# One joint stage for attention, GLU products, conv and the sample's value pass in a hybrid decoder layer

### Which function is being tuned?

```python
u = rms_norm(h, g_norm)
z = u @ w_in                                  # 2048 -> 7168
q, k, v, gate_a, cu, gate_c = split(z)        # 4 x 1024, 2048, 1024
q, k = partial_rope(q), partial_rope(k)       # 8 heads, 2 maps of 64, 16 of them rotated
p = softmax(mask(q @ k.T / 8))                # a sample reads 128 pages of 128 cached keys
a = p[map 0] - lam * p[map 1]
o_att = rms_norm(a @ v, g_subln) * 0.8 * silu(gate_a)
g = ca * sigmoid(cb)                          # GLU, 1024 channels
c = causal_dwconv(concat(hist, g), w_dw, b_dw)            # 31 taps a channel
o_conv = (silu(layer_norm(c)) @ w_pw) * silu(gate_c)
h = h + concat(o_att, o_conv) @ w_out
h = h + sigmoid(rms_norm(h, g_ple) @ w_pg) * (p_l @ w_ple)
y = rms_norm(h, g_final)
```

### What does the change do?

The barriers behind the first and the second stage go. gate_c moves ahead of the values and through DRAM, as gate_a does. GLU products, conv and the sample's value pass move into the attention stage, where a static list gives each step at most two of them on PE. Attention now runs in 192 pieces of a row (one map of one unit) of up to 1,024 keys, in two score slots of two banks. The maps are no longer combined ahead of the transposes: each goes through transposes and value products by itself, a column of ones beside the values gives the sum of the exponentials, and POOL combines the two results. DVE takes all eight conv tiles, its taps spread over the pieces by the number of keys, and the GLU multiplication; ACT keeps the sigmoid. The norm and the pointwise product of the conv group come behind attention. x and y lie in DRAM so that a partition's part of a block is contiguous, and the last stage's x is loaded without a barrier before it. The norms of the context tokens stand later in the order of the first stage.

```diff
-    DVE_TILES, PE_TILES = (0, 1, 2, 3, 4), (5, 6, 7)
...
+def attention_pieces():
+
+    rows, pieces = [], []
+    for r in range(128):
+        qt, h, m = r // 16, r // 2 % 8, r % 2
         nctx = 256 * (qt // 2 + 1)
         n = nctx + 256 * (qt // 2) + 128 * (qt % 2 + 1)
-        maps = []
-        for m in range(2):
-            nb = -(-n // 512)
-            banks = [(at + k) % 4 for k in range(nb)]
-            at = (at + nb) % 4
-            pieces, k = [], 0
-            while k < nb:
-                w = 2 if k + 1 < nb and banks[k] != 3 and (k + 2 <= nb) else 1
-                c0 = 512 * k
-                pieces.append((banks[k], c0, min(512 * w, n - c0)))
-                k += w
-            maps.append((n, nctx, banks, pieces))
-        rows.append(maps)
-    return rows
+        mine = []
+        for c0 in range(0, n, 1024):
+            mine.append(len(pieces))
+            pieces.append((r, c0, min(1024, n - c0)))
+        rows.append((qt, h, m, n, nctx, mine))
+    return rows, pieces
...
+        for n in range(14, 21):
+            pool_keys(30 + 5 * (n - 14), min(64, 35 + 5 * (n - 14)))
             pool_slab(n)
...
+    DVE_TILES, POOL_TILES = (0, 1, 2, 3, 4, 5, 6, 7), ()
...
+    def extra_products():
+
+        glu = [("glu", oc, k, ab) for oc in range(8) for k in range(3) for ab in range(2)]
+        val = [("val", i) for i in range(32)]
+        steps, number = [], {}
+        ng = nv = 0
+        for s in range(LAST):
+            mine = [("mx",), ("peak",)] + glu[0:4] if s == 0 else []
+            ng = 4 if s == 0 else ng
+            if s - 10 in BATCH:
+                mine.append(("turn", BATCH[s - 10]))
+            while ng < 48 and (len(mine) < 2 or s == 0) and 4 + 44 * share(s) / 0.62 >= ng:
+                mine.append(glu[ng])
+                ng += 1
+            while nv < 32 and len(mine) < 2 and s > 0 and 32 * (share(s) - 0.05) / 0.91 >= nv:
+                mine.append(val[nv])
+                nv += 1
+            for i in mine:
+                number[i] = len(number)
+            steps.append(mine)
+        assert ng == 48 and nv == 32
+        return steps, number
...
+    def tap_steps(tiles, a, b):
+
+        taps = [(oc, j) for oc in tiles for j in range(32)]
+        out, n = [], 0
+        for s in range(LAST):
+            mine = []
+            while n < len(taps) and (share(s + 1) - a) / (b - a) * len(taps) > n:
+                mine.append(taps[n])
+                n += 1
+            out.append(mine)
+        assert n == len(taps)
+        return out
+
+    DVE_TAPS, POOL_TAPS = tap_steps(DVE_TILES, 0.09, 0.98), tap_steps(POOL_TILES, 0.17, 0.97)
...
+        elif j < 31:
+            eng.wait_ge(*done.at("tap", oc, j - 1))
+            eng.scalar_tensor_tensor(out=av, in0=gT[:, oc, :, j:j + 256], scalar=wdw[:, oc, j:j + 1], in1=av, op0=ALU.mult,
+                                     op1=ALU.add).then_inc(*done.mark("tap", oc, j))
...
+    def pe_scores(s):
+        r, c0, w = PIECES[s]
+        qt, h, m, n, nctx, _ = ROWS[r]
+        if s >= 2:
+            pe.wait_ge(*ac.at("exp", s - 2))
...
+    def pe_turn(k):
+        r, c0, w = PIECES[k]
+        pe.wait_ge(*ac.at("exp", k))
+        if k >= 1:
+            pe.wait_ge(*ac.at("aT", k - 1))
+        for j in range(w // 128):
+            ins = pe.transpose(turn_view[:, j, :], pb[r % 3][:, c0 + j * 128:c0 + (j + 1) * 128], identb[:])
+        ins.then_inc(*mm.mark("T", k))
...
+            ins = pe.matmul(ps[:, 5, m * 129:(m + 1) * 129], aT[k % 2][:, j, :], vb[:, kb, h, :], start=(key == 0), stop=(key == n - 128))
+        ins.then_inc(*mm.mark("PV", k))
...
+    def pe_att():
+        pe.wait_ge(*ac.at("ev", GV + 67))
+        for i in EXTRA[0]:
+            pe_extra(i)
+        pe.wait_ge(*o_in.at("q"))
+        pe.wait_ge(*rot_in.at(3))
+        for s in range(LAST):
+            if s < NP:
+                pe_scores(s)
+            if 2 <= s < NP + 2:
+                pe_turn(s - 2)
+            if s > 0:
+                for i in EXTRA[s]:
+                    pe_extra(i)
+            if 3 <= s < NP + 3:
+                pe_values(s - 3)
...
+    def act_exp(r):
+        for s in ROWS[r][5]:
+            c0, w = PIECES[s][1:]
+            act.wait_ge(*vd.at("nm", r))
+            if r >= 3:
+                act.wait_ge(*mm.at("T", ROWS[r - 3][5][-1]))
+            act_step(("exp", s), pb[r % 3][:, c0:c0 + w], score_view(s, w), AF.Exp, bias=nm[:, r % 3:r % 3 + 1])
...
+    def act_sigmoid(i):
+        j, n = 3 * i[1] + i[2], TOK_G[i[2]][1]
+        act.wait_ge(*mm.at(*i))
+        if j >= 2:
+            act.wait_ge(*vd.at("glu", (j - 2) // 3, (j - 2) % 3, 1))
+        act_step(i, sgb[j % 2][:, 0:n], dense_view(i, 128, n), AF.Sigmoid)
...
+        for s in range(LAST):
+            if s < NP and ROWS[PIECES[s][0]][5][-1] == s:
+                act_exp(PIECES[s][0])
+            for i in EXTRA[s - 1] if s > 1 else ():
+                if i[0] == "glu" and i[3] == 0:
+                    act_sigmoid(i)
+            u = UNIT_OUT.get(s)
+            if u is not None:
+                b = u // 2
+                act.wait_ge(*mm.at("PV", ENDS[u]))
+                if b >= 2:
+                    act.wait_ge(*po.at("onb", b - 2))
+                act_step(("o", u), osb[b % 2][:, u % 2], ps[:, 5, 0:258].rearrange("p (m d) -> p m d", m=2), AF.Copy)
+            if 1 <= s < NP + 1:
+                k = s - 1
+                w = PIECES[k][2] // 128
+                act.wait_ge(*mm.at("T", k))
+                if k >= 2:
+                    act.wait_ge(*mm.at("PV", k - 2))
+                act_step(("aT", k), aT[k % 2][:, 0:w, :], turn_view[:, 0:w, :], AF.Copy)
...
+    def dve_peak(s):
+        r, c0, w = PIECES[s]
+        mine = ROWS[r][5]
+        i = r % 3
+        dve.wait_ge(*mm.at("S", s))
+        if r >= 3:
+            dve.wait_ge(*ac.at("exp", ROWS[r - 3][5][-1]))
+        out = nm[:, i:i + 1] if len(mine) == 1 else smx[:, i, s - mine[0]:s - mine[0] + 1]
+        dve.tensor_reduce(out=out, in_=score_view(s, w), axis=AX.X, op=ALU.max, negate=True).then_inc(*vd.mark("nm", r))
...
+    def dve_att():
+        for i in EXTRA[0]:
+            dve_extra(i)
+        for s in range(LAST):
+            if s < NP:
+                dve_peak(s)
+            for i in EXTRA[s - 1] if s > 1 else ():
+                dve_extra(i)
...
+            for tap in DVE_TAPS[s]:
+                conv_tap(dve, vd, acc, *tap)
...
+        act.wait_ge(*vd.at("cs"))
+        act.wait_ge(*mm.at("PV", NP - 1))
+        for oc in range(8):
+            if oc >= 2:
+                act.wait_ge(*mm.at("csum", oc - 2))
+            act_step(("sqb", oc), sqb[oc % 2][:], cT[:, oc, 0:NTOK], AF.Square)
...
-    nc.all_engine_barrier()
...
+    sp_att()
     sp_fin()
+    pool_att()
+    pool_tail()
     pool_fin()
+    pe_att()
+    pe_tail()
     pe_fin()
+    act_att()
+    act_tail()
     act_fin()
+    dve_att()
+    dve_tail()
```

More of the change, by code:

```diff
@@ L100, in dout @@
         return nc.dram_tensor(name, list(shape), dtype, kind="ExternalOutput").ap()
-    xT_own = din("xT_own", [D, OWN])
-    xT_ctx = din("xT_ctx", [D, S])
+    x_norm = [din(f"x_norm{i}", [128, 16, NORM[i][1]]) for i in range(6)]
+    x_tok = [din(f"x_tok{i}", [128, 16, TOK[i][1]]) for i in range(3)]
     pT_own = din("pT_own", [256, NTOK])
@@ L126, in emit @@
     sel16 = din("sel16", [48, 10])
-    o_yT = dout("o_yT", [D, NTOK])
+    o_yT = [dout(f"o_yT{i}", [128, 16, TOK[i][1]]) for i in range(3)]
     o_kT = dout("o_kT", [8, 128, S])
@@ L218, in emit @@
[L218 to L228, removed]
@@ L246, in emit @@
-    fsg = [at(f"fsg{i}", U + 24672 + 1376 * i, [128, 342]) for i in range(3)]
+    vst2 = [at(f"vst2{i}", W + 16384 + 1024 * i, [128, 256]) for i in range(4)]
+    qT = at("qT", Q, [128, 8, NTOK], BF16)
+    oT = at("oT", Q, [128, 8, NTOK], BF16)
+    pb = [at(f"pb{i}", C + 4096 * i, [128, 2048], BF16) for i in range(3)]
+    aT = [at(f"aT{i}", C + 12288 + 2048 * i, [128, 8, 128], BF16) for i in range(2)]
+    osb = [at(f"osb{i}", C + 16384 + 2080 * i, [128, 2, 2, 129]) for i in range(2)]
+    onb = at("onb", C + 20544, [128, 2, 128], BF16)
@@ new lines, in emit @@
+    gat = [at(f"gat{i}", C + 21056 + 512 * i, [128, 2, 128], BF16) for i in range(2)]
+    sgb = [at(f"sgb{i}", C + 22080 + 2048 * i, [128, 512]) for i in range(2)]
+    acc = at("acc", C + 26176, [128, S])
+    dacc = at("dacc", C + 30272, [64, 512])
+    gT = at("gT", W + 24576, [128, 8, 4, 286], BF16)
+    cT = at("cT", W + 24576, [128, 8, 1144], BF16)
+    acc2 = at("acc2", W + 42880, [128, S])
+    hist = at("hist", W + 46976, [128, 8, 31])
+    cvo = at("cvo", W + 47968, [128, 8, 30])
+    htmp = at("htmp", 211584, [128, 8, 31])
@@ new lines, in emit @@
+    vc = [at(f"vc{i}", W + 16384 + 4096 * i, [128, 2048], BF16) for i in range(2)]
+    vself = at("vself", U + 32800, [1, 1024], BF16)
+    hT = [at(f"hT{i}", X + 16384 + 21888 * i, [128, 16, TOK[i][1]]) for i in range(3)]
+    LN0 = X + 16384 + 43776
```

(206 more changed lines are left out.)

867 lines of the change are left out of this document (258 added, 609 removed).

### Where does the old version spend its time?

How to read it: one execution, slowest core, us unless ns; L and a number is a source line. 1 busy time by engine, 2 the same in 40 slices (tenths; PEclk the granted TensorE clock), 3 DMA queues, 4 the chain that set the end, 5 groups by cost and what they waited for, 6 DMA issues and landing times. The chain is left out here.

```text
span 2217.7 us, 24436 instructions; the slowest of 8 cores (2157.6 to 2217.7 us)
## 1 busy us (share of the span) xinstructions
PE 1422.5 (64%) x8415; PEld 800.5 (36%) x8415; DVE 1095.1 (49%) x1301; ACT 630.1 (28%) x1271; POOL 320.1 (14%) x266
## 2 busy tenths in 40 slices
PE   2437665544896698790654666666666666399895
PEld 0224433322784253250431222222222323266553
DVE  1322323356566779999232444455555563024444
ACT  1233211100221014530502333344444452001223
POOL 0002313142122452000111211110111101000000
PEclk9778887767998799895875555555555555699998
DMA  9555498777866682011129433322222211908013
GB/s 230 137 104 64 93 112 150 117 156 192 235 202 206 196 203 49 1 20 19 20 48 163 79 67 62 62 48 43 53 39 43 38 20 37 220 1 152 1 52 101
DMA packets 80755, 212.67 MB, mean 96 GB/s; under 512 B 19830, under 2 KB 52218, under 8 KB 66428
## 3 DMA queue, kind: packets, MB, share of 16 engines
q0 software_dynamic: 25504, 150.48, 34.5%
q1 hardware_dynamic: 55132, 60.64, 10.6%
HBM read 267.45 MB, written 23.87 MB: 131 GB/s over the span
## 5 line engine op out<-in xcount | busy, mean ns | idle before, releaser
L513 PE MATMUL ps<-uT,wb 128*128 128x382 bf16 (+5 forms) x2304 | 379.1, 329 | 186.3 <-DMA wb<-w_in_sl 86.6
L513 PEld LDWEIGHTS ps<-uT,wb 128*128 128x128 bf16 x2304 | 221.7, 102 | 343.5 <-issue 210.2
L906 DVE TENSOR_TENSOR kc<-kc,qrep 128x2048 f32<-128x2048 f32 (+1 forms) x65 | 162.6, 2502 | 250.3 <-DMA kc<-cache_k,idx 250.1
L271 ACT ACTIVATE pb<-ps,nm 128x1024 bf16<-128x1024 f32 (+3 forms) x192 | 178.6, 933 | 283.1 <-DVE nm L1248 137.2
L1106 PE MATMUL ps<-identb,pb 128*128 128x128 bf16 x608 | 80.0, 305 | 224.0 <-DVE pb L1271 222.9
L1244 DVE TENSOR_REDUCE smx<-ps 128x1 f32<-128x1024 f32 (+3 forms) x128 | 130.9, 1054 | 157.6 <-PE ps L1094 79.8
L924 DVE SCALAR_TENSOR_TENSOR acc<-gT,wdw,acc 128x1024 f32<-128x1024 bf16 x150 | 196.6, 1311 | 15.7
L1091 PE MATMUL ps<-kT,qT 64*128 64x512 bf16 (+3 forms) x384 | 168.4, 494 | 51.0 <-DMA qT<-scr_qr 36.8
L1373 PE MATMUL ps<-oT,wf 128*128 128x342 bf16 (+1 forms) x768 | 132.0, 316 | 40.1 <-DVE hT L1442 38.3
L415 POOL DMA_INDIRECT kc<-cache_k,idx x64 | 95.7, 1495 | 397.2 <-DVE sS L909 391.3
L909 DVE TENSOR_REDUCE sS<-kc 128x32 f32<-128x2048 f32 (+1 forms) x65 | 147.5, 2269 | 7.4 <-DVE kc L906 0.9
(11 more groups left out here) (168 smaller groups left out, 1721.0 us busy)
## 6 DMA issues: line engine op xcount, KB each, us to landing
wb<-w_in_sl POOLq DMA_DIRECT2D x28, 1024.0 KB, 11.9
wf<-w_out_sl POOLq DMA_DIRECT2D x8, 1024.0 KB, 32.2
wf<-w_pg_sl POOLq DMA_DIRECT2D x8, 1024.0 KB, 14.2
xb<-xT_own SPq DMA_DIRECT2D x8, 764.0 KB, 21.1
xb<-xT_ctx SPq DMA_DIRECT2D x8, 684.0 KB, 8.9
hT<-xT_own SPq DMA_DIRECT2D x8, 684.0 KB, 28.0
o_yT<-hT SPq DMA_DIRECT2D x8, 684.0 KB, 4.8
o_kT<-zf SPq DMA_DIRECT2D x8, 512.0 KB
```

The costliest lines, as they stand in the source:

```text
L271: act.activation(out=out, in_=in_, func=func, **kw).then_inc(*ac.mark(*key))
L513: ins = pe.matmul(ps[0:rows, bank(g), 0:n], lhs(c), rhs(c), start=(c == 0), stop=(c == kc_ - 1))
L906: dve.tensor_tensor(out=kq, in0=kv, in1=qrep[0:r, 0:1024].unsqueeze(1).to_broadcast([r, n, 1024]), op=ALU.mult).then_inc(*vd.mark("kq", j))
```

### What were the times without the change?

| | |
|---|---|
| time, median of 3 | 2225.38 us (2213.71 to 2228.31) |
| profiled execution | 2219.67 us; span of the slowest core 2217.7 us |
| spans of all cores | 2157.6 to 2217.7 us, granted clock 0.737 to 0.752 |
| busy, whole span | PE 1422.5, DVE 1095.1, ACT 630.1, POOL 320.1 us |
| attention: idle of PE until | qT from DRAM 36.8 us, combined maps (pb) 222.9 us |
| attention: idle of ACT until | the maximum of a row (nm) 137.2 + 57.8 us |
| attention: busy PE, 608 transposes of combined maps and 608 value products | 80.0 and 78.0 us |
| last stage: idle of PE until | hT 38.3 us |

### Faster or slower?

Change in run time: -8.1%.

| | before | after |
|---|---|---|
| time, median of 10 | 2215.99 us (2205.94 to 2228.31) | 2039.49 us (2033.34 to 2081.83) |
| ratio after to before | | 0.9187, 95% interval 0.916 to 0.9214 |
| spans by core | 2157.6 to 2217.7 us | 1970.3 to 2022.4 us |
| granted clock, whole span | 0.737 to 0.752 | 0.799 to 0.815 |

A forecast was written before the change was run, and what follows sets the result against it. DVE was taken to bound attention once conv and GLU products overlap it. The terms 815 + 700 + 90 + 306 sum to 1911 us, against 2225 before; predicted 1915 us, range 1830 to 2060 us.

The forecast's parts named there:

- joint stage: Attention with GLU products and conv taps beside it: 700 us, about 600 us of busy DVE plus waits.
- first scores at: Start of attention's scores, behind the values and the 24 gate_c products: put at 815 us.
- norm and pointwise product: Conv group's moments, norm and pointwise product behind attention, with nothing beside them: 90 us, against 136 us before.
- final stage: Last stretch of the kernel: loses its wait for hT, about 38 us, and takes 306 us, against 344 before.
- The front: Stretch up to the values: keeps its 688 us and adds the gate_c products, about 58 us; keys' loads paced as before.
- DVE was to set the pace: In attention with conv and GLU: denser work raises the clock to 0.7 to 0.9, leaving DVE, about 600 us, as pace.
- waits for the two slots: In attention with conv and GLU: waits for score slots and product bursts, bringing about 600 us of DVE to 700 us.
- a full clock: PE's work in attention with the GLU products, if its clock is full: some 400 us.
- the low one: PE's work in attention with the GLU products, if its clock stays low: 438 + 160 + 260 = 858 us.

### Why the time fell inside the range and the prediction was wrong in what sets the pace

The prediction was 1915 us with a range of 1830 to 2060; measured were 2039 us, near its upper end, and the ratio 0.9187. A gain of 310 us was forecast and about 180 us came; the time lies inside because the range reached 145 us above the forecast. The main cause of the gain is that conv taps and GLU products now run beside attention, in time in which its engines waited for each other. With all GLU products and taps put ahead of attention in the changed kernel, and nothing else altered, it took 1.0344 of the kernel before in place of 0.9187: the overlap is worth 0.116 of that time, some 256 us. Then DVE's 8 tiles stand bare: the exponentials waited 344.5 us for them. These 256 us may be more than the overlap with attention alone is worth, since the kernel before had at least run taps beside products and this one did not; how they divide is open.

Point by point, in the profiled core, with the joint stage from the first scores to the last value product:

| term | predicted | measured |
|---|---|---|
| first scores at | 815 us | 844 us (795 to 845 by core) |
| joint stage | 700 us | 794 us |
| norm and pointwise product | 90 us | 84 us |
| final stage | 306 us | 300 us |
| sum | 1911 us | 2022 us |

- The front was to last 688 us to the end of the values and 58 us more for the gate_c products moved there. The last value products ended at 813 us, so it grew by some 125, where 58 were forecast. I had taken the loads as paced much as before; but in the queue that carries weights and gathered keys, 38 gathers stood ahead of the last block of values, and now 60 do, with the four blocks for gate_c. These 26 blocks of 1 MB (1,048,576 bytes) take about 136 us at the 201 GB/s of that stretch, an estimate from this window of the kernel after (length, busy PE, PEld, DVE, ACT and POOL, clock, DMA share, GB/s):

```profile
700.00:800.00 100.00, 81.16 (x691) 69.39 (x690) 57.76 (x26) 20.84 (x60) 19.62 (x15) 0.89 0.74 201
```

- PE's waits for weights, first in the front of the kernel before (core 4, to 688 us), then of the one after (core 1, to 844 us), with us in total, times and the longest:

```profile
PE ps L513 <- DMA wb<-w_in_sl: 71.0, 3, 32.8
```

```profile
PE ps L490 <- DMA wb<-w_in_sl: 153.3, 10, 28.0
```

- By core these waits were 55 to 105 us before and 140 to 165 us after. That the queue's order causes them is argued from program and traces; no run tried another order. The forecast of 815 us for the first scores was off by only 29 us by luck: it put the end of the values at 746 us, 67 too early, and left 69 us behind it without naming them, where 31 us were needed.
- The joint stage is the step that failed: DVE was to set the pace ("so that DVE sets the pace"), 600 us busy and 100 us of waits, 700 us in all. The busy time was right (579 us) and so was the granted clock (0.75, forecast 0.7 to 0.9, up from 0.54). But DVE does not set the pace. With 29 of 31 taps left out, DVE lost 288 us and the stage 62 us (791 to 729, medians of the cores). With the GLU products cut to a sixteenth the stage lost 43 us (at a lower clock, 0.65), with both cuts 118 us, and 672 us were left in which PE was busy 497, ACT 423 and DVE 291 us.
- What paces it is a loop through three engines: a row of two pieces fills both score slots, so its exponential (ACT), the next scores, transposes and value products (PE, in program order) and the maximum (DVE) follow one another. Without taps and products such a round took 6.9 us in the median, against 8.2 us in the full kernel; single rounds of the same shape took 7.4 us at a granted clock of 0.50 and 5.5 us at 1.00, so PE's clock is in the loop too, and no run held it fixed. Changing nothing but PE's order, the transposes ahead of the scores, lengthened the stage by 63 us. I had foreseen waits for the two slots, but put 100 us for them on top of DVE's busy time, where 212 us stood beside it: the 100 us is the term that was too small.
- ACT's part had no term: the sigmoids of the GLU alternate with exponentials and cost 43 table loads of 1.28 us in the stage. With an exponential in place of the sigmoid ACT lost 57 us and the stage 31 us; the total did not show it (ratio 0.9163, 0.8992 to 0.9335). The Trainium skill, "ScalarE: Activation LUTs", section "What ACT_TABLE_LOAD costs", gives about 1283 ns for a load, and the trace agrees with 1283 ns; the drain that it adds to each switch is not seen apart in any run here.
- PE's busy time of 585 us lies between the forecasts for a full clock ("some 400"; half of 858 is 429) and for the low one (858). At either level the trace shows eight transposes of 128 columns: 1.06 us at the lower and 0.61 us at the higher. The Trainium skill, "TensorE: Matmul & The Clock Gate", section "Wait — 56ns, not 53.3ns?", has 106.7 and 55.6 ns between the starts of such matmuls; seven steps differ by 0.36 us by that page, and by 0.45 us in the trace, where the last one's own length is in it too.
- The last two terms came out close, 84 us for 90 and 300 for 306. The 90 us were not worked out: the 136 us of before, less 37 us of waiting for qT and 28 us of gate_c products in that stretch, leave 71. In the final stage, 344 us before, the wait for hT fell from 38.3 us to 0.5 us, since its load no longer stands behind a barrier; its 44 us are the rest of the measured gain.

### What carries over to other kernels?

Work that fills the waits of a loop through several engines costs a fraction of its own time as long as no engine fills up: here 288 us of DVE cost 62 us, and products that had kept PE busy for 150 us cost 43, the clock that they raised included. So ask of such a stage how long one round of its loop is (slots, program order, the longest branch), and not which engine has the largest sum; the sum is only a lower bound. An in-order queue makes its order part of the loop: what frees the next scores goes first. Here 130 us of transposes put ahead of them cost 63 us.

### What did the runs show that I had not expected?

- The new form of attention alone raised the clock: 0.70 to 0.78 by core for attention with products and taps ahead of it, 0.67 without taps and products, against 0.54 before. The GLU products brought it only from 0.65 to 0.75. PE does twice the transposes and value products now, so denser PE work came partly from doing more of it.
- Attention with the value pass, alone, took 554 us (median of the cores, without its first rows) in the kernel that had conv and products ahead of it, and 672 us in the one that kept all waits, table loads and short products between its pieces. The skeleton of joint work costs up to some 120 us before it does any; the table loads may be 31 us of that, as measured in the full kernel, and the lower clock of the second kernel (0.67 against 0.75) is in it; the rest was not taken apart. From the first scores to the last value product attention took 671 us in the kernel before, as long as with the skeleton: the gain is the work put beside it.
- The medians of the time of the first scores differed between chips: 830 us in the profile of the changed kernel and 854 to 877 us in the five altered kernels that had the same front, on chips on which the kernel before took 2238 to 2241 us and not 2216. So stages were compared by their lengths, and totals by ratios.
